# Dilated keys and values in shared weight chunks, with the keys turned afterwards

### What does this kernel compute?

```python
# xn = rmsnorm(x) [tokens, 1024];  w_in [1024, ...]
qd, kd, vd = (xn @ w_in[:, cols]).reshape(b, s, 12, 64)   # 768 columns each: 3 groups x 4 heads x 64
for g, (window, dil) in enumerate(((128, 1), (512, 4), (2048, 16))):
    logits = q . k[t - dil*j] * 64**-0.5 + bias           # j = 0..128
    lse = logsumexp(logits);  o = exp(logits - lse) @ v[t - dil*j]
y_c = combine_groups(outs, lses) @ w_br_dil
# stick-breaking attention (b) runs beside it, on its own q, k, v of 512 columns
# outputs also hold every new key and value row, of the prompt and of one sample token a core
```

### What was edited?

Before, chunk dk multiplied weight columns (stationary) by all slots: two of N=512 and two of N=128 (every fourth slot) a row block, three products each; chunk dv multiplied slots (stationary) by 256 weight columns, four blocks and once every fourth slot. Now chunk kv holds the keys and values of group 0 side by side, 512 columns, and kv4 those of group 1. Slots are stationary for both, N=512. The keys then lie slot by slot and are turned by ten transposes (tk) into k1T and k4T. kv1 shares SBUF with kT, so its eviction waits for the last stick logits (sz3) and for the copy of the own keys. The stages of attention hang on other tiles.

```diff
-for _kind, _own in (("sv", [("dq", 0, COLS, k) for k in range(0, KC, 2)]),
-                    ("dk", [("dq", 1, REST, 0), ("dq", 1, REST, 4), ("dk", 1, REST, 0), ("dk", 1, REST, 4)]),
-                    ("dv", [("dv", 1, REST, 0), ("dv", 1, REST, 4)])):
...
+for _kind, _n, _width, _k in (
+        [tile for k in range(0, KC, 2) for tile in (("sv", 0, COLS, k), ("dq", 0, COLS, k))]
+        + [("kv", 0, COLS, 0), ("kv4", 0, COLS, 0), ("kv4", 0, COLS, 2), ("kv", 0, COLS, 2), ("kv4", 0, COLS, 4), ("kv4", 0, COLS, 6),
+           ("kv", 0, COLS, 4), ("dq", 1, REST, 0), ("dq", 1, REST, 4), ("kv", 0, COLS, 6)]
+        + [(kind, 1, REST, k) for kind in ("dk", "dv") for k in (0, 4)]):
+    cut(_kind, _n, KC, _width, (_k,))
...
-           ("dk", 0): ["dk1_0", "dk1_1", "dk4"], ("dv", 0): ["dv1_0", "dv1_1", "dv4"]}
-KV_END = LAST["dv", 0] + 1
+           ("kv", 0): [f"d{b}" for b in range(4)]}
+KV_END = LAST["dv", 1] + 1
+BANKS_FREE = LAST["kv", 0] + 1
...
-STAGES = [(6, "ks", 0), (7, "ks_", 0), (7, "ok", 0), (13, "ks", 1), (13, "ks_", 1), (21, "ks", 2), (21, "ks_", 2), (25, "ok", 1),
-          (27, "ks", 3), (27, "ks_", 3)]
+STAGES = [(6, "ks", 0), (7, "ks_", 0), (7, "ok", 0), (13, "ks", 1), (13, "ks_", 1), (21, "ks", 3), (21, "ks_", 3), (25, "ks", 2),
+          (25, "ks_", 2), (30, "ok", 1)]
...
-           (16, "st", 1), (16, "st_", 1), (18.5, "so", 0), (18.5, "so_", 0), (18, "sz", 2), (20.5, "doff", 0),
-           (20.5, "doff_", 0), (20, "pe", 2), (22.5, "so", 1), (22.5, "so_", 1), (22, "dt", 0), (22, "dt_", 0),
-           (24.5, "sz", 3), (24, "st", 2), (24, "st_", 2), (24, "pe", 3), (24, "do", 0), (26.5, "so", 2), (26.5, "so_", 2),
-           (26, "st", 3), (26, "st_", 3), (26, "do", 1), (28.5, "so", 3), (28.5, "so_", 3), (28, "do", 2), (29, "do", 3),
-           (29, "do_", 0), (30, "dred", 0), (31, "dred_", 0)]
+           (16, "st", 1), (16, "st_", 1), (18, "sz", 2), (19.5, "so", 0), (19.5, "so_", 0), (20, "doff", 0),
+           (20, "doff_", 0), (20, "pe", 2), (22.5, "so", 1), (22.5, "so_", 1), (22, "dt", 0), (22, "dt_", 0),
+           (23, "sz", 3), (24, "st", 2), (24, "st_", 2), (25.5, "so", 2), (25.5, "so_", 2), (25, "pe", 3), (25, "do", 0),
+           (26, "st", 3), (26, "st_", 3), (27, "do", 1), (28, "so", 3), (28, "so_", 3), (29, "do", 2), (31, "do", 3),
+           (31, "do_", 0), (32, "dred", 0), (33, "dred_", 0)]
+STAGES += [(27, "tk", 4), (27, "tk_", 4), (28, "tk", 0), (28, "tk_", 0), (29, "tk", 1), (29, "tk_", 1)]
...
+                elif kind == "kv":
+                    await_bank(act, "sz3")
+                    for key in KV_USES["kv", 0]:
+                        if on_scalar(key):
+                            t = int(key[-1])
+                            copy(kv1[:, t, :], await_bank(act, key)[:, :], scale=rs[:, RC + t:RC + t + 1]).then_inc(taken(key), 1)
...
             def make_low(u):
-                if chunk_of(u) in KV_USES and chunk_of(u) != ("sk", 0) and u != FIRST["sv", 0]:
+                if chunk_of(u) in ALL_ROWS and chunk_of(u) != ("sk", 0) and u != FIRST["sv", 0]:
                     sample_product(u)
...
+                        await_bank(dve, "sz3")
+                        dve.wait_ge(own_k_made, 1)
+                        ins = nc.vector.tensor_scalar(kv1[:, t, :], src[:, :], rs[:, RC + t:RC + t + 1], None, ALU.mult)
...
-                elif kind == "dk":
-                    ends = [three(to(t)[:, :], w_parts(u, c0 + P * t, P), x_parts(kc, slots), first, last) for t in range(2)]
...
-                        ins = three(out[:, P * t:P * t + P], w_parts(u, c0 + P * (2 + t), P), x_parts(kc, fours),
-                                    first and t == 0, last and t == 1)
...
-                        ins = three(out[:, 2 * P * (b % 2):2 * P * (b % 2) + 2 * P], x_parts(kc, blocks[b]),
-                                    w_parts(u, c0, 2 * P), first and b % 2 == 0, last and b % 2 == 1)
...
-                    ends.append(three(to(2)[:, 0:2 * P], x_parts(kc, fours), w_parts(u, c0 + 2 * P, 2 * P), first, last))
+                else:
                     ends = [three(to(b)[:, :], x_parts(kc, blocks[b]), w_parts(u, c0, COLS), first, last) for b in range(4)]
...
+                if kind == "kv4":
+                    for i in range(k):
+                        ins = three(bank_of(u)[:, :] if i == 0 else bank[SPOT[chunk_of(u)][0]][:, :], x_parts(k0 + i, fours),
+                                    w_parts(u, width * i, width), k0 + i == 0, k0 + i == KC - 1)
...
+            def turn_keys(t):
+
+                out = open_bank(pe, f"tk{t}")
+                if t == 4:
+                    await_taken(pe, ("kv4", 0))
+                    for j in range(2):
+                        ins = turn(out[:, P * j:P * j + P], kv4[:, P * j:P * j + P])
+                else:
+                    for key in KV_USES["kv", 0]:
+                        await_taken(pe, key)
+                    for b in range(4):
+                        ins = turn(out[:, P * b:P * b + P], kv1[:, b, P * t:P * t + P])
+                ins.then_inc(full(f"tk{t}"), 1)
```

More of the change, by code:

```diff
@@ L121, in is_whole @@
         return kc // 4 in WHOLE_HIDDEN
-    return kind in ("a", "b") and kc in (2, 3) or kind not in ("a", "b", "c") and kc in WHOLE
+    return kind in ("a", "b") and kc in (2, 3) or kind not in ("a", "b", "c", "kv4") and kc in WHOLE
 def split_columns(u):
     kind, n, k0, k, width = TILES[u]
-    if (kind, n) in KV_USES:
+    if (kind, n) in ALL_ROWS:
         return KC * P
@@ L160 @@
 KV_USES = {("sk", 0): [f"k{t}" for t in range(4)], ("sv", 0): [f"v{b}" for b in range(4)],
-           ("dk", 0): ["dk1_0", "dk1_1", "dk4"], ("dv", 0): ["dv1_0", "dv1_1", "dv4"]}
-KV_END = LAST["dv", 0] + 1
+           ("kv", 0): [f"d{b}" for b in range(4)]}
+KV_END = LAST["dv", 1] + 1
+BANKS_FREE = LAST["kv", 0] + 1
 FULL_BY_TILE = {keys[-1]: LAST[chunk] for chunk, keys in KV_USES.items()}
-KV_CHUNKS = list(KV_USES)
+ALL_ROWS = [*KV_USES, ("kv4", 0)]
 SPLIT_TILES = [u for u in range(NT) if split_columns(u)]
@@ L170, in on_scalar @@
 def on_scalar(key):
-    return key in ("v1", "v3", ("sq", 0))
+    return key in ("v1", "v3", "d1", "d3", ("sq", 0))
 STAT_STEP = 3
-STAGES = [(6, "ks", 0), (7, "ks_", 0), (7, "ok", 0), (13, "ks", 1), (13, "ks_", 1), (21, "ks", 2), (21, "ks_", 2), (25, "ok", 1),
-          (27, "ks", 3), (27, "ks_", 3)]
+STAGES = [(6, "ks", 0), (7, "ks_", 0), (7, "ok", 0), (13, "ks", 1), (13, "ks_", 1), (21, "ks", 3), (21, "ks_", 3), (25, "ks", 2),
+          (25, "ks_", 2), (30, "ok", 1)]
 STAGES += [(STAT_STEP + 0.5, "stat", 0), (8, "tq", 0), (10.5, "dz", 0), (10, "sz", 0), (12.5, "dz", 1), (12, "sz", 1),
            (12, "pe", 0), (14.5, "dz", 2), (14, "st", 0), (14, "st_", 0), (14, "pe", 1), (14, "dz", 3), (16.5, "dz_", 0),
[4 rows of a table removed]
-           (29, "do_", 0), (30, "dred", 0), (31, "dred_", 0)]
[4 rows of a table added]
+           (31, "do_", 0), (32, "dred", 0), (33, "dred_", 0)]
+STAGES += [(27, "tk", 4), (27, "tk_", 4), (28, "tk", 0), (28, "tk_", 0), (29, "tk", 1), (29, "tk_", 1)]
 STAGES += [(30, "tdq", 0), (31, "tdq_", 0), (31, "tdq", 1), (32, "tdq_", 1), (32, "tdk", 0), (33, "tdk_", 0), (34, "dvs", 0), (35, "dvs_", 0)]
@@ L216 @@
     for _name, _n in PLAN_HALF[_u] + PLAN[_u]:
-        if _name in ("sz", "st", "so", "ks", "lt", "lx", "tdq", "tm", "th", "tu"):
+        if _name in ("sz", "st", "so", "ks", "lt", "lx", "tdq", "tk", "tm", "th", "tu"):
             _keys = [f"{_name}{_n}"] + {"lx": [f"ly{_n}"], "lt": [f"lu{_n}"]}.get(_name, [])
@@ L222 @@
             continue
-        USES["R" if _u < KV_END else "B"] += _keys
+        USES["R" if _u < BANKS_FREE else "B"] += _keys
 READS = {"dvs": 2, "stat": 2, "statm": 2, "so0": 2, "so1": 2, "so2": 2, "so3": 2, "lu0": 2, "lu1": 2, "lo": 2, "slo": 2, "tq": 4, "tdq0": 4,
@@ L324, in decoder_step @@
         put = kv_of()
-        kT, v, k1T, v1 = (put(n, [P, a, b]) for n, a, b in (("kT", 4, S), ("v", 4, S), ("k1T", 2, S), ("v1", 4, 2 * P)))
+        v = put("v", [P, 4, S])
+        put("ahead_of_kT", [P, D])
+        kT, k1T = put("kT", [P, 4, S]), put("k1T", [P, 2, S])
+        put = kv_of()
+        put("ahead_of_kv1", [P, 3 * D])
+        kv1 = put("kv1", [P, 4, S])
         tg = kv_of()("tg", [W, 3, D])
@@ L356, in decoder_step @@
         k4T = place("k4T", [P, 2, QUARTER])
-        v4 = place("v4", [P, 2 * P])
+        kv4 = place("kv4", [P, S])
         own = {n: place("own_" + n, [W, 2 * P]) for n in ("dk", "dv")}
@@ L416, in decoder_step @@
         w_last = [sem(f"w_last{i}") for i in range(HALVED)]
-        sample_summed, own_k_made, v_out = (sem(n) for n in ("sample_summed", "own_k_made", "v_out"))
+        sample_summed = [sem(f"sample_summed{n}") for n in range(len(ALL_ROWS))]
+        own_k_made, v_out = sem("own_k_made"), sem("v_out")
         x_sample_made, xs_hi, xs_lo = (sem(n) for n in ("x_sample_made", "xs_hi", "xs_lo"))
@@ L587, in _ @@
                 if n == KV_END // 2 + after:
```

(85 more changed lines are left out.)

### What did one profiled run look like?

One profiled execution on the slowest core, in us unless ns is written; L12 is line 12 of the kernel. 1 busy time (PEld: TensorE's weight loads), 2 busy tenths in 40 slices (PEclk: granted clock), 3 DMA queues, 4 the chain that ended last, 5 costly groups with the idle time before them and its releaser, 6 DMA issues.

```text
span 347.4 us, 5048 instructions; the slowest of 8 cores (345.1 to 347.4 us)
## 1 busy us (share of the span) xinstructions
PE 332.2 (96%) x1896; PEld 238.3 (69%) x1896; DVE 250.8 (72%) x332; ACT 201.9 (58%) x309; POOL 64.7 (19%) x78
## 2 busy tenths in 40 slices
PE   6999999998999999999988999998999999999992
PEld 6777677776899888999745765445455555656981
DVE  0589993668669661667779686898788888857672
ACT  2779632457384542555179665654687777646551
POOL 3007803546200372124900000000000000000000
PEclk9999999999999999999999999999999999999999
DMA  7999799888998579999999989999999999999941
GB/s 174 331 333 327 280 297 279 220 251 191 278 222 247 174 262 275 236 250 244 340 337 320 267 288 324 341 317 336 345 339 325 346 333 355 337 333 335 293 183 31
DMA packets 18509, 98.10 MB, mean 282 GB/s; under 512 B 2971, under 2 KB 3303, under 8 KB 9381
## 3 DMA queue, kind: packets, MB, share of 16 engines
q1 hardware_dynamic: 14117, 83.38, 74.6%
q0 software_dynamic: 3776, 13.89, 15.3%
q10 hardware_dynamic: 592, 0.51, 0.5%
HBM read 96.82 MB, written 6.44 MB: 297 GB/s over the span
## 4 chain that ended last, share of the span: by engine, by line
PE 70%; DMA 11%; DVE 9%; ACT 4%; issue 4%; SPq 0%; DVEq 0%; ACTq 0%
PE bankM L1401 39%; PE bankB L1401 24%; DMA ring<-in_w_dram 9%; DVE rlow L1048 4%; PE bankR L1401 3%; PE bankZ L1401 3%; DMA xr<-in_x_dram 2%; ACT whi L720 2%; PE bankB L1404 1%; DVE mix L1048 1%; PE bankR L1404 1%; DVE mtmp L1051 1%; DVE h L1048 1%; DVE sample_sum_of L1051 0%; DVE pw L1288 0%
## 5 line engine op out<-in xcount | busy, mean ns | idle before, releaser
L1048 DVE TENSOR_TENSOR rlow<-ring,whi 128x1024 fp32r<-128x1024 f32 (+3 forms) x141 | 155.7, 1133 | 42.8 <-ACT whi L720 40.9
L720 ACT ACTIVATE whi<-ring 128x1024 fp32r<-128x1024 f32 (+3 forms) x141 | 133.8, 977 | 53.5 <-DMA ring<-in_w_dram 36.9
L1401 PE MATMUL bankM<-whi,xm 128*66 128x512 f32 (+1 forms) x154 | 48.6, 379 | 0.2 <-DVE rlow L1048 0.2
L1401 PE MATMUL bankM<-whi,hgs 128*66 128x512 f32 x112 | 40.1, 416 | 0.9 <-DVE hgs L1048 0.9
L1401 PE MATMUL bankM<-whi,hids 128*66 128x256 f32 (+1 forms) x168 | 39.5, 325 | 0.4 <-DVE rlow L1048 0.3
L1401 PEld LDWEIGHTS bankM<-whi,xm 128*66 128x66 f32 x154 | 20.7, 136 | 14.1 <-issue 2.6
L621 POOL DMA_INDIRECT kv<-in_kpool_dram,offs x16 | 21.7, 1359 | 44.6 <-DVE offs L1139 23.1
L1401 PE MATMUL bankM<-rlow,xm 128*66 128x512 f32 (+1 forms) x77 | 27.8, 361 | 0.0
L1401 PE MATMUL bankM<-rlow,hids 128*66 128x256 f32 (+1 forms) x84 | 26.7, 318 | 0.0
L1401 PEld LDWEIGHTS bankM<-whi,hids 128*66 128x66 f32 x168 | 22.0, 136 | 6.9 <-DVE rlow L1048 0.9
L1401 PE MATMUL bankB<-whi,xsh 128*128 128x256 f32 (+1 forms) x72 | 26.3, 365 | 0.0
(11 more groups left out here) (271 smaller groups left out, 549.0 us busy)
## 6 DMA issues: line engine op xcount, KB each, us to landing
ring<-in_w_dram SPq DMA_DIRECT2D x71, 1024.0 KB, 9.7
ring<-in_w_dram SPq DMA_DIRECT2D x5, 512.0 KB, 13.1
xr<-in_x_dram SPq DMA_DIRECT2D x8, 257.0 KB, 10.0
out_win_k_dram<-in_win_k_dram POOLq DMA_DIRECT2D x3, 534.0 KB
out_win_v_dram<-in_win_v_dram POOLq DMA_DIRECT2D x3, 534.0 KB
brow<-in_bgate_dram SPq DMA_DIRECT2D x3, 264.0 KB
bias<-in_bias_dram SPq DMA_DIRECT2D x1, 704.0 KB, 16.1
ring<-in_w_dram SPq DMA_DIRECT2D x2, 256.0 KB, 7.1
```

Of the source, the lines that this page charges most:

```text
L720: return nc.scalar.activation(out, in_, ACT.Copy, **kw)
L1048: return nc.vector.tensor_tensor(out, a, b, op)
L1401: return nc.tensor.matmul(out, lhsT, rhs, start=start, stop=stop, **kw)
```

### How fast was the old version?

| | before |
|---|---|
| median of 3 runs (lowest, highest) | 349.11 us (348.75, 349.48) |
| the profiled execution: its time, its span | 349.21 us, 347.4 us |
| PE busy | 332.2 us (96%), 1896 matmuls |
| VectorE busy | 250.8 us (72%) |
| ScalarE busy | 201.9 us (58%) |
| moved by DMA | 98.10 MB, mean 282 GB/s |
| chain that ended last | PE 70%, DMA 11%, DVE 9%, ACT 4%, issue 4% |

### What did the forecast say?

TensorE was taken to bound the changed stretch, 83 to 140 us. Saving 5.8 us of matmuls, less 1.1 for transposes, gave about 4.7; less 0.7 for waits, net 4 us: 345.1 us, range 341.8 to 348.4.

### Did it help?

The kernel now needs 1.0% more time.

The changed kernel takes 353.3 us, the median of eight executions (351.05 to 353.92), against 348.93 us for the kernel before beside it, the median of ten. The ratio over all executions, which is not the plain ratio of those two medians, is 1.0104 with a 95% interval of 1.0077 to 1.0131: about 1% slower.

A forecast was written before the change was run, and what follows sets the result against it.

The forecast's parts named there:

- Matmul time saved: New chunks' row blocks, 83 to 140 us: fewer short matmuls save 5.8 us, ten transposes cost 1.1, net about 4.7.
- The transfers leave room: DMA engines from 115 to 126 us: busy 0.64, 4 us idle, so transfers were not expected to hold back the saving.
- the later weight wait: A 17.9 us wait on a weight transfer that starts when TensorE frees its slot; claimed to move earlier as well.
- The waits inside the stretch: Short new tiles, 83 to 140 us: VectorE's work and evictions waiting for the last stick logits; 0.7 us taken off.
- the strongest other way: Bunched stages: TensorE waits on ScalarE and VectorE two or three times, 2 to 3 us each; 350.5 us; slower given 0.09.

### Why was the prediction wrong?

The forecast was 345.1 us (341.8 to 348.4), 0.86 for faster; the kernel takes 353.3 us beside 348.9. Below, value pages are rows that GpSimd gathers for the sample token, in four groups with one product each, and the ring is the row of buffers through which the weights stream.

**Matmul time saved: right.** Fewer and wider matmuls were to save 5.8 us, ten transposes to cost 1.1. A row block of the new chunks takes 3.5 to 3.7 us, where the old ones took 4.2 and 3.5 was forecast. (The forecast called the chain of waits before the change almost wholly matmuls; from 95.7 to 103.8 us it runs over ScalarE and VectorE. No such piece stands there after.) With the third and fourth value-page products of the changed kernel moved to three tiles later, where they hardly wait for their pages (0.9 us on one core), the convolution tiles start 6.6 us earlier than before the change. 2.0 us of that are the two products themselves, now behind that point; the other 4.6 us are the saving, forecast at 4.7.

**"The transfers leave room": this step failed.** I read four idle microseconds of the transfers between 115 and 126 us as room, and took the later weight wait, 17.9 us on a transfer that starts when its slot comes free, to move earlier with TensorE. The start moved and the landing did not. On core 1, with the two page products moved later, that transfer started at 148.7 us where it was 154.0 before the change, and landed at 173.4 where it was 172.0. The idle time is not spare capacity for later: the ring is full there and its transfers wait for slots. A slot comes free when both tiles of a pair are done, and up to tile 25 the new order is no earlier than the old: on core 1 the transfer that takes the slot of tile 25 is issued at 119.5 us, before the change at 117.0. The saving comes in the last four tiles ahead of the convolution, which are all narrow. By the trace the transfers then idle more (share 0.43 to 0.75 from 115 to 126 us, 0.58 to 0.82 before) and are near full from about 130 us on, with weights, gathered pages and window copies. Being earlier behind that point buys a wait: with the page products moved later, TensorE stood 1.8 to 9.1 us for weights near 175 us, its clock fell for 3 to 10 us, and the kernel took 354.0 us, beside 351.2 for the kernel before. With five late copies left out besides, that wait was gone and the middle core 3.5 us ahead of a control with the same copies left out. That the order of tiles keeps the slots late is read from the traces; another order was not tried, nor the same copies at a later time.

**The waits inside the stretch: forecast at 0.7 us, with 2 to 3 us as the strongest other way, and both looked at the wrong engines.** I named ScalarE and VectorE. It was the gathered pages. Two buffers hold the four groups of value pages, so the third product depends on the first through four gathers, which land 14.8 us after the start of the first on core 1. Before, 16.7 us lay between the starts of those products; on the new, shorter tiles there are some 10 us of work. All eight cores wait 1.7 to 4.9 us. The old chunks with the products bunched wait too, 0.9 to 4.0 us on six cores, at the fourth product, and take 1.0198 of their time (1.0051 to 1.0345); with fewer copies, moving the products later is worth 2.8 us (350.3 to 347.5). VectorE did hold TensorE, for 1.3 to 1.9 us on four cores, once the page wait was out of the way.

**The clock: left out of the forecast.** It fell to 0.5 behind most of these waits, so they cost more than they lasted: on core 1 a wait of 4.7 us, then a product of 1.94 us instead of 1.06 and matmuls of 0.58 us instead of 0.36. The Trainium skill, "TensorE: Matmul & The Clock Gate", section "HAM oscillation — how this bites in real kernels", describes such falls to the half rate behind waits for DMA; the trace agrees, with 0.66 as core 1's mean of 130 to 140 us. But filling the page wait with matmuls kept the clock up near 135 us and brought no time clear of noise (1.0083 of the kernel before, for 1.0104), as TensorE then waited 1.7 to 4.7 us for the weights near 175 us and the clock fell there on six cores.

**The main cause**, then, is that the saved 4.6 us meet two DMA limits: the gathers of value pages, whose products stand too close together on the shortened tiles (a wait of 1.7 to 4.9 us), and the supply of weights, near full from 130 us on (a wait of up to 3.9 us, and up to 9.1 once the first is removed). Either turns the saving into idle TensorE, and the fall of the clock behind the idle time makes it a loss. The middle core's mean clock is 0.988 after the change, and 0.996 in the kernel before beside the variants; by my estimate that 0.008 of 350 us is 5.6 us at half clock, which costs 2.8 us. Removing both waits brings the saving to the middle core, 3.5 us of 4.6.

Not settled is how the 1% divides between the two waits, and why the slowest core gains nothing once both are eased (347.5 beside 347.3 us). Single cores of the first four stay at 343 to 348 us there, where the others mostly need 338 to 341. In the one profiled execution the two latest cores each had a fall of the clock, one of them near 10 us, before anything that the change touches. The same early fall stands on the slowest core of the changed kernel in its profile, 3 to 4 us late by 124 us, and on no core before, so a part of the measured loss may be chance of this kind.

### What carries over to other kernels?

Where TensorE and the transfers are both near full, ask for a saving not only how large it is but when it comes, and whether a buffer is then free for the transfers to use it; idle transfers ahead of a full stretch are no room unless slots come free earlier. When tiles shrink, measure in microseconds every distance that was set in tiles, above all from the release of a gather's buffer to its next use. Count a new idle stretch of TensorE as dearer than its length, for the clock may fall behind it. And where the time is that of the slowest of eight cores, look first at why that core is the slowest: here it was late before it reached the changed code.

### What did the runs show of the hardware?

- A wait of 2.3 us (core 7 of the changed kernel) was followed by the lower clock, while one of 2.7 us on core 6 was not. With the page products moved three tiles later, one of 1.3 us on core 7 was, and one of the same length on core 6 was not.
- In seven of the eight profiled executions, of old and new chunks alike, one to four cores had the clock down for 3 to 7 us between about 8 and 20 us. Such a core reached its first value-page product 1.7 to 4.0 us behind the earliest core, and in each of the seven the slowest core was one of them.
- Leaving out five DRAM-to-DRAM copies, 2.6 MB of 98.1, took 3.5 us off the kernel before (350.8 to 347.3 us, the latter from two executions), in which no wait for them shows on TensorE. The Trainium skill, "DMA: Bandwidth & Descriptors", section "Issuing engines are not separate DMA queues", says that transfers of all issuing engines interleave on the same 16 DMA engines; the run agrees, since the copies are issued by GpSimd and the weights by SyncE.
- The same transfer of 1 MB of weights has a median of 11.5 to 14.2 us from issue to landing between 100 and 180 us in these kernels (core 1), and single ones take 24.7 us.
